# Attention heads of all tiles as one stream, the bias row written 16 times, and the backward recurrence's sum and gate product on GpSimd

### What does this kernel compute?

```python
proj = rmsnorm(x, ln1) @ w_in                      # q, k, v, xr, gr
s = einsum('bnqkgd,bnskd->bnkgqs', q, k) + bias    # bias[rel] by head, masked to |rel| <= 128
m = maximum(max(s), sink)
p = exp(s - m); denom = sum(p) + exp(sink - m)
attn = (p / denom) @ v
xc = centred_depthwise_conv(xr, conv_w, conv_b)
h_f = scan(a[0], u[0]); h_b = scan(a[1], u[1], reverse=True)
lru = (h_f + h_b) * gelu(gr)
mixed = concatenate([rmsnorm(attn, g_a), rmsnorm(lru, g_l)])
x = x + mixed @ w_out
x = x + hierarchical_moe(rmsnorm(x, ln2))
```

### Which lines change?

Steps of the attention stage become parts of one stream of heads. In iteration i TensorE forms the scores of head i, transposes the probabilities of head i - 2 and multiplies those of head i - 3 with v, where a negative number is a head of the tile before. The scores' result and the probabilities share four buffers, the maxima and sums have two each. The projections are cut into pieces by two tables; q's transposes and normalisation follow one tile later. The sums at a tile's end, its normalisation and its high and low parts move into the iterations of the next tiles. The sum of the backward with the forward scan, and its product with the gate, move from VectorE to GpSimd. The bias row goes to memory 16 times for each head and not 128 times, and is read back by 8 transfers and not by one. SyncE's order of loads and stores follows. The diff, cut to its core:

```diff
+SPREAD = 16
...
-        neg_max = sb("neg_max", [P, HEADS])
-        exp_sum = sb("exp_sum", [P, HEADS])
+        neg_max = [sb(f"neg_max{i}", [P, HEADS]) for i in range(2)]
+        exp_sum = [sb(f"exp_sum{i}", [P, HEADS]) for i in range(2)]
...
-        s_buf = [att_buf[:, i, :] for i in range(2)]
-        p_buf = [att_buf[:, 2 + i, :] for i in range(2)]
+        p_buf = [att_buf[:, i, :] for i in range(4)]
...
-            for t in range(3):
-                tile_step(Step(t // 2, t % 2), proj=True, attn=t >= 2, edge=t - 2, previous=False)
-            with eng.Fori(0, (NT - 4) // 2) as i:
-                tile_step(Step(1 + i, 1), proj=True, attn=True, edge=None, previous=True)
-                tile_step(Step(2 + i, 0), proj=True, attn=True, edge=None, previous=True)
+            for t in range(5):
+                tile_step(Step(t // 2, t % 2), proj=True, attn=t >= 2, edge=t - 2)
+            with eng.Fori(0, (NT - 6) // 2) as i:
+                tile_step(Step(2 + i, 1), proj=True, attn=True, edge=None)
+                tile_step(Step(3 + i, 0), proj=True, attn=True, edge=None)
...
-            sp.dma_start(scr["bias"], bias_row[:, None, :].to_broadcast([HEADS, P, RELS])).then_inc(bias_spread, 16)
+            sp.dma_start(scr["bias"], bias_row[:, None, :].to_broadcast([HEADS, SPREAD, RELS])).then_inc(bias_spread, 16)
...
-            shifted = bass.AP(scr["bias"].tensor, P - 1, [[RELS - 1, P], [P * RELS, HEADS], [1, KEYS]])
-            sp.dma_start(bias[:, :, :], shifted).then_inc(bias_loaded, 16)
+            for p in range(0, P, SPREAD):
+                shifted = bass.AP(scr["bias"].tensor, P - 1 - p, [[RELS - 1, SPREAD], [SPREAD * RELS, HEADS], [1, KEYS]])
+                sp.dma_start(bias[p:p + SPREAD, :, :], shifted).then_inc(bias_loaded, 16)
...
+                if third:
+                    m = s.half - 1
+                    wait(pool, hf_in, 16 * (m + 1))
+                    wait(pool, carried, NGRP + m + 1)
+                    nc.gpsimd.tensor_tensor(h_b[:, :, :], h_b[:, :, :], h_f[:, :, :], ALU.add).then_inc(both, 1)
+                    wait(pool, both, m + 1)
+                    wait(pool, gel_in, 16 * (m + 1))
+                    nc.gpsimd.tensor_tensor(h_b[:, :, :], h_b[:, :, :], gel[:, :, :], ALU.mult).then_inc(gated, 1)
+                if attn and earlier(edge, 1):
+                    root_o(t - 3)
                 if proj:
...
+                    root_k(t)
+                    root_q(t)
...
+                for i in range(HEADS):
+                    if i == 4 and earlier(edge, 1):
+                        square_o(b - 1)
+                    if i == 7 and proj:
+                        square_q(t)
+                        copy_kT(t)
+                    wait(act, neg_ready, 8 * b + i + 1)
+                    nc.scalar.activation(p_buf[i % 4][:, c0:c1], p_buf[i % 4][:, c0:c1], ACT.Exp,
+                                         bias=neg_max[par][:, i:i + 1], scale=-1.0,
+                                         accum_out=exp_sum[par][:, i:i + 1]).then_inc(probs_ready, 1)
+                    if i % 2 == 1 and (i > 1 or earlier(edge, 1)):
+                        pT_copy(*lagged(b, i, 2, edge))
+                    if i == 3 and proj:
+                        square_k(t)
+                    if i == 7 and earlier(edge, 1):
+                        high_a(b - 1)
...
+                    if first and i < 2:
+                        backward_decays(2 * i)
+                        backward_decays(2 * i + 1)
+                    if first and 2 <= i < 4:
+                        backward_tanh(2 * i - 4)
+                        backward_tanh(2 * i - 3)
+                    if third and 4 <= i < 6:
+                        high_l(2 * i - 8)
+                        high_l(2 * i - 7)
+                    if third and i == 6:
+                        wait(act, sq_mm, s.half)
+                        nc.scalar.activation(sq, h_b[:, :, :], ACT.Square).then_inc(squared, 1)
+                    if first and i == 6:
                         square_a()
...
                 for i in range(HEADS):
+                    if i == 3 and prev:
+                        divide_o(b - 1)
                     wait(dve, scores_done, 8 * b + i + 1)
...
+                    wait_apart(dve, pT_done, 8 * b + i - 3, scores_passed)
                     nc.vector.tensor_tensor_reduce(
...
+                        out=p_buf[i % 4][:, c0:c1], in0=S_ps[i % 2][:, c0:c1], in1=bias[:, i, c0:c1],
                         scale=1.0, scalar=neg_sink[:, i:i + 1], op0=ALU.add, op1=ALU.min,
...
+                        accum_out=neg_max[par][:, i:i + 1]).then_inc(neg_ready, 1)
+                    if i % 2 == 0 and (i > 0 or prev):
+                        pT_copy(*lagged(b, i, 2, edge))
+                    if i == 0 and prev2:
+                        low_a(b - 2)
+                    if i == 1 and prev:
+                        denominators(b - 1, 1 - par)
+                    if i == 1 and prev_q:
+                        scale_q(t - 1)
+                    if i == 2 and fourth:
+                        keep_squares(s.half - 2)
+                    if i == 3 and prev_q:
+                        copy_qT(t - 1, 1 - par)
+                    if i == 4 and prev:
+                        mean_o(b - 1)
                     if i == 4 and proj:
+                        sum_k(t)
+                    if i == 5 and proj:
+                        scale_k(t)
+                    if i == 5 and prev:
+                        norm_o(b - 1)
+                    if i == 7 and proj:
                         sum_q(t)
...
+                    elif second:
+                        if i == 0:
+                            variance(NGRP + s.half - 1)
+                        if i == 4:
+                            backward_inputs()
+                        if i in (5, 6):
+                            scan(2 * i - 10)
+                            scan(2 * i - 9)
+                    if third:
+                        m = s.half - 1
+                        if i == 5:
+                            wait(dve, l_stored, 32 * (m + 1))
+                        if i in (5, 6):
+                            low_l(2 * i - 10)
+                            low_l(2 * i - 9)
+                sink_part(b, par)
...
+            KV_AT = (0, 3, 6, 8, 8, 8, 8, 8, 8)
+            Q_AT = (0, 0, 0, 1, 3, 5, 7, 8, 8)
...
+                    wait(pe, neg_ready, 8 * b + i - 1)
+                    nc.tensor.matmul(S_ps[i % 2][:, c0:c1], qT[par][:, i, :], kT[:, bass.ds(k0 + c0, c1 - c0)],
+                                     start=True, stop=True).then_inc(scores_done, 1)
+                    if i >= 2 or prev:
+                        probs_T(*lagged(b, i, 2, edge))
+                    if proj and KV_AT[i + 1] > KV_AT[i]:
+                        project_kv(KV_AT[i], KV_AT[i + 1])
+                    if i == 2 and prev_q:
+                        transpose_q(t - 1, b)
+                    if proj and Q_AT[i + 1] > Q_AT[i]:
+                        project_q(Q_AT[i], Q_AT[i + 1])
+                    if i == 1 and fourth:
+                        wait(pe, kT_ready, t if edge != NT - 2 else NT)
+                        sum_squares(s.half - 2)
+                    if i == 6 and prev:
                         transpose_a(b - 1)
...
+                    if i == 6 and proj:
+                        transpose_k(t, s.half)
+                    if i >= 3 or prev:
+                        probs_v(*lagged(b, i, 3, edge))
...
-        "bias": dram("s_bias", (HEADS, P, RELS)),
+        "bias": dram("s_bias", (HEADS, SPREAD, RELS)),
```

More of the change, by code:

```diff
@@ L479, in _, with store_a, tile_step @@
             sp.sem_inc(l_stored, 32)
-            def tile_step(s, proj, attn, edge, previous):
+            def store_a(b):
+                wait(sp, al_ready, b + 2)
+                for name, part in (("a_hi", a_hi), ("a_lo", a_lo)):
+                    sp.dma_start(scr[name][b * P:(b + 1) * P, :] if isinstance(b, int) else scr[name][bass.ds(b * P, P), :],
+                                 part[:, :, :].bitcast(F32).rearrange("p c q -> p (c q)")).then_inc(a_stored, 16)
+            def tile_step(s, proj, attn, edge):
                 t, par = s.t, s.parity
                 b = t - 2
-                n, first, second, third = lru_work(s, edge)
-                more = edge is None or edge < NT - 3
-                if attn and (edge is None or edge < NT - 3):
+                first, second, third, fourth = lru_work(s, edge)
+                if not attn:
+                    return
+                if edge is None or edge < NT - 3:
                     wait(sp, kv_mm, t)
@@ L489, in tile_step @@
                     load_h(t + 1, 1 - par)
-                if second and more:
+                if earlier(edge, 2):
+                    store_a(b - 2)
+                if second and (edge is None or edge < NT - 2):
+                    n = s.half - 1
                     wait(sp, var_ready, NGRP + n + 1)
```

(174 more changed lines are left out.)

242 lines of the change are left out of this document (85 added, 157 removed).

### What does the profiler show before the change?

How to read it: one execution, slowest core, us unless ns; L and a number is a source line. 1 busy time by engine, 2 the same in 40 slices (tenths; PEclk the granted TensorE clock), 3 DMA queues, 4 the chain that set the end, 5 groups by cost and what they waited for, 6 DMA issues and landing times. The chain is left out here.

```text
span 2040.6 us, 32518 instructions
## 1 busy us (share of the span) xinstructions
PE 1785.5 (87%) x10567; PEld 1550.1 (76%) x10568; DVE 1122.6 (55%) x1816; ACT 1075.4 (53%) x1704; POOL 333.0 (16%) x432
## 2 busy tenths in 40 slices
PE   6298998779888888689994499999999999999997
PEld 5288897567777776578883388888888888888886
DVE  3153555565666565433345276688875848556452
ACT  3155766654545455311111286688865858556462
POOL 1000000101110110200005322222222222222221
PEclk9598998899989998799996699999999999999999
DMA  7443343442323221365554588799996969757651
GB/s 219 129 145 131 128 162 138 169 151 93 123 103 103 96 102 59 121 212 191 185 195 128 189 297 282 263 360 368 365 344 213 348 216 323 262 177 258 210 171 35
DMA packets 173363, 396.26 MB, mean 194 GB/s; under 512 B 17848, under 2 KB 43920, under 8 KB 173296
## 3 DMA queue, kind: packets, MB, share of 16 engines
q1 hardware_dynamic: 156232, 352.64, 49.1%
q0 software_dynamic: 16960, 42.92, 8.5%
q10 hardware_dynamic: 120, 0.03, 0.0%
HBM read 309.49 MB, written 95.73 MB: 199 GB/s over the span
## 5 line engine op out<-in xcount | busy, mean ns | idle before, releaser
L2154 DVE TENSOR_TENSOR ring_w_lo<-ring_raw,ring_w_hi 128x1024 fp32r<-128x1024 f32 x380 | 444.7, 1219 | 120.8 <-ACT ring_w_hi L2104 120.8
L2104 ACT CAST ring_w_hi<-ring_raw 128x1024 fp32r<-128x1024 f32 x372 | 370.9, 1048 | 0.0
L2222 PE MATMUL moe_U_ps<-ring_w_hi,moe_x_hi 128*128 128x256 f32 x752 | 215.0, 286 | 0.0
L2226 PE MATMUL moe_U_ps<-ring_w_hi,moe_x_lo 128*128 128x256 f32 x752 | 211.6, 281 | 0.0
L2225 PE MATMUL moe_U_ps<-ring_w_lo,moe_x_hi 128*128 128x256 f32 x752 | 211.1, 281 | 0.0
L1209 PE MATMUL J_ps<-h_area,w_hi 128*128 128x256 f32 x512 | 155.3, 303 | 47.6 <-DVE h_area L819 40.1
L2222 PE MATMUL moe_G_ps<-ring_w_hi,moe_x_hi 128*128 128x512 f32 x376 | 149.7, 398 | 2.5 <-DVE moe_x_lo L2159 2.5
L2222 PE MATMUL moe_Y_ps<-ring_w_hi,moe_h_hi 128*128 128x512 f32 x376 | 151.7, 404 | 0.0
L2225 PE MATMUL moe_G_ps<-ring_w_lo,moe_x_hi 128*128 128x512 f32 x376 | 149.5, 397 | 0.0
L2226 PE MATMUL moe_G_ps<-ring_w_hi,moe_x_lo 128*128 128x512 f32 x376 | 149.5, 397 | 0.0
L2226 PE MATMUL moe_Y_ps<-ring_w_hi,moe_h_lo 128*128 128x512 f32 x376 | 149.4, 397 | 0.0
(11 more groups left out here) (311 smaller groups left out, 4105.9 us busy)
## 6 DMA issues: line engine op xcount, KB each, us to landing
ring_raw<-in_w_gate SPq DMA_DIRECT2D x64, 1024.0 KB, 7.9
ring_raw<-in_w_up SPq DMA_DIRECT2D x64, 1024.0 KB, 7.8
ring_raw<-in_w_down SPq DMA_DIRECT2D x64, 1024.0 KB, 10.1
x_in<-in_x SPq DMA_DIRECT2D x16, 512.0 KB, 5.4
s_h_hi<-h_area SPq DMA_DIRECT2D x16, 512.0 KB, 2.7
s_h_lo<-h_area SPq DMA_DIRECT2D x16, 512.0 KB, 4.0
h_area<-s_h_hi SPq DMA_DIRECT2D x16, 512.0 KB, 4.5
h_area<-s_h_lo SPq DMA_DIRECT2D x16, 512.0 KB, 5.7
```

The costliest lines, as they stand in the source:

```text
L2104: nc.scalar.copy(w_hi[:, n, :], raw[:, n, :]).then_inc(w_hi_ready, 1)
L2154: nc.vector.tensor_tensor(w_lo[:, n, :], raw[:, n, :], w_hi[:, n, :], ALU.subtract).then_inc(w_ready, 1)
L2222: leading = nc.tensor.matmul(out, hi, w_hi[:, slot, cols], start=first, stop=False)
L2226: return nc.tensor.matmul(out, lo, w_hi[:, slot, cols], start=False, stop=last)
```

### How fast was the old version?

| | before |
|---|---|
| time, median of 3 runs | 2041.21 us (2039.99 to 2044.94) |
| time of the profiled execution | 2042.21 us |
| its span | 2040.6 us |
| mean granted TensorE clock | 0.939 |
| busy: TensorE matmul | 1785.5 us (87%) |
| busy: VectorE | 1122.6 us (55%) |
| busy: ScalarE | 1075.4 us (53%) |
| busy: GpSimd | 333.0 us (16%) |
| first and last score matmul of the attention stage | 381.8 us, 840.4 us |

### Faster or slower?

The kernel now needs 6.1% less time.

| | before | after |
|---|---|---|
| time, median of 4 runs | 2040.6 us | 1916.49 us (1913.18 to 1918.32) |
| ratio, 95% interval | | 0.9391 [0.9365, 0.9416] |
| time of the profiled execution, its span | 2042.21, 2040.6 us | 1913.18, 1911.6 us |
| mean granted TensorE clock | 0.939 | 0.968 |
| first attention score, from the span's start | 381.8 us | 341.0 us |

Of the 129 us by which the span is shorter, 40.8 lie ahead of the first attention score, 83.8 in the attention stage, -2.7 between the stages and 7.1 behind them. The last piece was between 1175 and 1184 us in all ten profiles of this study, whatever the kernel, and is not explained further; the 7.1 us are not put down to the change.

The account below looks back on a forecast made before the run. The prediction took TensorE's work, with its idle time and lower clock, to bound the attention stage, where alone the change acts. Waits of 30 us plus clock of 12 us made 42 us off 2041.2: 1999 us, between 1970 and 2028.

Parts of the forecast that it names:

- The bias write: Smaller write of the bias rows, said to lie far ahead of any wait in the rows; counted as nothing.
- Waits of the attention stage: TensorE's waits for the head pipeline in the attention stage: half of 60.7 us goes, 30 us gained.
- three large waits: TensorE's waits in attention: 32.4 us for ScalarE's exponentials, 16.0 for its copies of turned probabilities, 12.3 for the normalised output row.
- The clock: TensorE in attention: fewer gaps keep its clock nearer 1.00, some 3 us per 50 over half the stage, about 12 us.
- VectorE's two operations: Operations of 9.8 and 9.7 us over the attention stage leave VectorE; off the path, worth 0 to 2 us.
- The way to the other side: GpSimd takes some 10 us per sum or product, ScalarE then TensorE wait, time near 2065 us; slower given 0.09.

Follow-up runs that it names:

- tiles drained: Against the changed kernel, the last heads of every tile are transposed, copied and multiplied with v before the next tile's first score: 1952.56 us.
- one head of lead: Against the changed kernel, probabilities are transposed one head after their scores, not two, and multiplied with v two heads after; tiles still run on: 1947.46 us.

### Why was the prediction wrong?

The forecast was 1999 us, between 1970 and 2028, where the kernel took 1916.49 us. Its direction was right, its sum of 42 us was a third of the measured 124 us. The gain has two places. Some 84 us come from the new order of the attention stage (458.6 to 374.8 us from first to last score), about half as less waiting of TensorE and half as a higher clock; 40 us come from the smaller bias write, far ahead of that stage. The forecast let the change act on the attention stage alone, and there it sized the clock at less than a third.

1. **The bias write, counted as nothing: 40 us.** The forecast said that the smaller write lies far ahead of any wait in its rows. Those rows began at 382 us, and the write's damage is done by 100 us. This is the first step that failed, a term put at nothing without a look at the place where it acts. With the bias rows alone changed, the kernel before took 2000.65 us in place of 2040.6. The cause is not the last reader, which came 300 us later, but the queue: 2 MB written from 8 partitions moved at 49 to 60 GB/s, SyncE's next seven issues took 4.1 to 14.6 us each, and the load of the next tile of x was issued 33 us later (at 76.3 us, at 43.1 after), so that TensorE stood still from 54 to 93 us. The page before shows it: in its 40 slices TensorE's row begins 6, 2, 9 and the clock's 9, 5, 9. The Trainium skill, "DMA: Bandwidth & Descriptors", section "Rules for kernel authors", says that an outermost dimension smaller than 16 confines a transfer to at most that many of the 16 DMA engines. The trace agrees for these 8 rows: the DMA share is 0.46 to 0.49 from 36 to 48 us, while they are written.

2. **Waits of the attention stage, sized at 30 us: 41.7 us.** The mechanism was right, the size somewhat low. Half of the three large waits, 60.7 us together, was assumed to stay; in the stage TensorE's idle time went from 64.2 to 22.5 us. The cause has several parts that overlap, and most of them were taken back out of the changed kernel, one upon the other. With a head's probabilities transposed one head after its scores and not two, and with every tile's last heads finished before the next tile begins, the time was 1957.37 us, stage 417.9 us and not 374.8; with the projections packed into six of a tile's eight heads besides, 1990.61 us and 446.0 us; with the recurrence's sum and product back on VectorE too, 1995.29 us and 448.2 us. So of the 83.8 us of stage 43.1 go with the second head of lead and the running on over tile ends, 28.1 more with the spread of the projections, 2.2 with the move to GpSimd, and 10.5 with what is left of the new order, whose cause stays open. Taken back in another order the shares differ: the packing by itself costs 11.1 us of stage.

3. **The clock, sized at 12 us: about 39 us.** This is the second step that failed, and the term that was mis-sized most inside the stage. It was taken from two windows whose clocks were 0.87 and 1.00, as 3 us for each 50 and over half of the stage. Two things are wrong in that. The 3 us are the difference between 46.27 and 43.31 us of busy time, but the slower window did 253 matmuls and the faster 272; at the slower window's 183 ns for each, 272 would have taken 49.7 us, so its own rows give some 6 us, if the two windows' matmuls are alike. And half of the stage (230 us) at 3 us for each 50 is 14 and not 12. The stage's own mean clock was 0.90, and 0.98 after. From the first score to the output projection TensorE was busy for 398.5 us before and 359.3 after with the same matmuls, 39.2 us less, and the clock stood at its lower level for 99 us before and 25 after. Around 572 us of the kernel before, a gap of 2.36 us had a clock of 1.00 ahead of it and of 0.50 behind it, and so did one of 1.85 us at 588 us; but of the six gaps of 2.4 us of the first kind, each in another pair of tiles, only three had the low clock behind them. The Trainium skill, "TensorE: Matmul & The Clock Gate", section "What's actually happening", says that the throttled state is the default and that activity releases it. The stretches ahead of and behind these two gaps agree: 1.00 ahead, 0.50 behind.

4. **VectorE's two operations, 0 to 2 us: right in the stage.** With the recurrence's sum and gate product put back on VectorE alone, the stage was 1.8 us longer; the whole was 7.4 us longer, with overlapping intervals of the ratios.

5. **The way to the other side did not come.** It wanted some 10 us for a sum or product on GpSimd. They took 2.4 us each in the kernel after, and TensorE waited for neither:

```profile
L585 POOL TENSOR_TENSOR xc<-xc,gel 128x1024 f32<-128x1024 f32 x8 | 19.0, 2377 | 0.6
L582 POOL TENSOR_TENSOR xc<-xc,h_f 128x1024 f32<-128x1024 f32 x8 | 19.0, 2370 | 5.6 <-DVE carry_b L1179 5.6
```

The Trainium skill, "GPSIMD Engine Reference", section "Elementwise — side-by-side cycle accounting", gives 1.96 times VectorE's time for an fp32 add at N = 2048; here, at 1024 elements a partition, it is 2370 against 1225 ns, 1.93 times.

### What carries over to other kernels?

Cost every hunk of a change at the place where it acts, not where its result is read: a transfer's price is also what stands behind it in its queue, and the page's 40 slices show a stretch in which every engine is nearly idle. Where TensorE is nearly the limit, a gap can cost twice, once as idle time and once as the slow matmuls behind it; over this stage the two were about equal, but in single edits the second was anything from a tenth of the first to more than it, so read it from the granted clock of the stretches behind the gaps. Compare busy times only for the same number of matmuls. Give each head or piece some of TensorE's own work, since a longer lead alone did not fill the heads that had none (11.1 us of stage). Measure parts of a schedule together as well as one by one, because they cover the same gaps.

### What did the runs show of the hardware?

- A write of 2 MB from 8 partitions to memory, in rows of 2 KB, ran at about 50 GB/s with the DMA engines half busy. In the kernel after, stores and a load over 128 partitions brought the same queue to about 400 GB/s from 40 to 46 us. Half the engines explain a factor of two; why each of them moved a fourth of the bytes as well was not tried.
- While it ran, the next seven issues on SyncE's queue took 4.1 to 14.6 us each, where most others take 0.3 to 1.4 us. The sequencer was held, and not only the data.
- A gap of TensorE does not always have a low clock behind it, and its length alone does not decide it. The kernel before has six gaps of 2.4 us in the middle of its stage, each in another pair of tiles; three of them (at 455, 572 and 688 us) were followed by a clock of 0.50 and three (at 514, 630 and 746 us) were not. With the tiles drained there are five gaps of 1.5 us: some 7 us at 0.50 followed those at 453 and 507 us, none those at 561, 612 and 663 us. With one head of lead the clock was 1.00 from 366.5 to 738 us, with fifteen gaps of 1.5 to 1.8 us in it. So idle time is a poor measure of what the clock will cost: 37.6 us of it in the stage came with 370.6 us of busy time (tiles drained), 42.5 us with only 359.4 us (one head of lead). What tells the gaps apart was not tried.
